# Conditioning weights read by row blocks, and the beta and alpha product behind the first projection

## What was changed

The conditioning's shift and scale weights are read as eight chunks of 128 rows and 2048 columns (one run of 8 KB per row) into eight slots with nothing ahead of them to wait for. Each chunk is multiplied by its 128 values of silu(c), four column tiles of 512 columns, all accumulated in one bank; one copy and four small products make the columns. Behind five chunks TensorE does eight more products of the identity with itself; it waits for the early constants (identity, ones, and a new fold matrix) behind chunk 0 and for the squares of x behind chunk 3. The beta and alpha weights (with 24 columns of zeros per block) are loaded behind the eight chunks, and their product runs on four column tiles behind k0; its fold and transpose run behind k1. The first half of k0 takes over the waits for h.

```diff
-        order = "c0 c1 c2 c3 k0 k1 q0 q1 v0 v1 ...
+        order = "k0 k1 q0 q1 v0 v1 ...
...
-        units, UNIT_OF = [], {}
+        units, UNIT_OF = [("ada", k) for k in range(KD)], {}
...
+        SLOT_OF = [i if i < KD else (i - KD) % MIX_RING for i in range(NU)]
...
+            if kind == "ada":
+                return A["w_ada"][c * P:(c + 1) * P, 0:2 * D]
...
-            act.dma_start(cst[:, 0:2 * P], A["cst"][:, 0:2 * P]).then_inc(s["const_in"], 16)
+            act.dma_start(cst[:, 0:EARLY], A["cst"][:, 0:EARLY]).then_inc(s["const_in"], 16)
...
-            for q in range(4):
-                turn_done("c", q)
-                act.activation(rows[:, q * 512:(q + 1) * 512], bank("c", q), ACT.Copy).then_inc(s["a_read"], 1)
-                if q == 1:
-                    act.wait_ge(s["ssx_e"], 1)
-                    act.activation(rmsb, rmsb, ACT.Sqrt).then_inc(s["rt_x"], 1)
+            act.wait_ge(s["ssx_e"], 1)
+            act.activation(rmsb, rmsb, ACT.Sqrt).then_inc(s["rt_x"], 1)
+            act.wait_ge(s["ada_k"], KD)
+            act.activation(rows[:, 0:512], B[1][:, :], ACT.Copy).then_inc(s["ada_a"], 1)
...
+            def warm(n):
+
+                for _ in range(n):
+                    pe.matmul(B[5][:, 0:P], ident, ident, start=True, stop=True)
+
+            def ada_chunk(k):
+
+                pe.wait_ge(landed[SLOT_OF[k]], 16)
+                for q in range(4):
+                    ins = pe.matmul(B[1][32 * q:32 * q + 32, :], sil3[:, k, :], slot(SLOT_OF[k])[:, q * 512:(q + 1) * 512],
+                                    start=(k == 0), stop=(k == KD - 1), tile_position=(0, 32 * q))
+                ins.then_inc(s["ada_k"], 1)
 
             pe.wait_ge(s["silu_c"], 1)
-            for q in range(4):
-                ada_pair(f"c{q}")
-                if q == 0:
-
+            for k in range(KD):
+                ada_chunk(k)
+                if k == 0:
                     pe.wait_ge(s["const_in"], 16)
+                if k == 3:
                     pe.wait_ge(s["sq_x"], 1)
                     sum8(B[7][:, 0:S], lambda k: ones, lambda k: gv[0][:, k * S:(k + 1) * S]).then_inc(s["ss_x"], 1)
-                if q:
-                    shift_scale_columns(q - 1)
-            shift_scale_columns(3)
-
-            pe.wait_ge(s["wba_in"], 16)
-            w8 = wba[:, :].rearrange("p (k n) -> p k n", k=KD)
-            for k in range(KD):
-                pe.wait_ge(s["h_ok"], k + 1)
-                ins = pe.matmul(B[7][0:8, 0:S], w8[:, k, :], hTk[:, k, :], start=(k == 0), stop=(k == KD - 1))
-            ins.then_inc(s["ba_ps"], 1)
+                elif k < KD - 1:
+                    warm(8)
+            pe.wait_ge(s["ada_a"], 1)
+            pick = ident.rearrange("p (q x) -> p q x", x=32)[:, :, 0]
+            for b in range(4):
+                out_cols = B[6][:, 0:16].rearrange("p (q b) -> p b q", b=4)[:, b, :]
+                ins = pe.matmul(out_cols, rows[:, b * P:(b + 1) * P], pick, start=True, stop=True)
+            ins.then_inc(s["col_ps"], 1)
+
+            def beta_alpha():
+
+                pe.wait_ge(s["wba_in"], 16)
+                w8 = wba.rearrange("p (k n) -> p k n", k=KD)
+                for k in range(KD):
+                    q = k % 4
+                    ins = pe.matmul(B[7][32 * q:32 * q + 32, 0:S], w8[:, k, :], hTk[:, k, :], start=(k < 4), stop=(k >= 4),
+                                    tile_position=(0, 32 * q))
+                ins.then_inc(s["ba_ps"], 1)
...
-            project("k0")
+            w = unit(UNIT_OF["k0"])
+            for k in range(KD):
+                pe.wait_ge(s["h_ok"], k + 1)
+                pe.matmul(B[USE["k0"] % 2][:, 0:S], w[:, k, 0:P], hTk[:, k, :], start=(k == 0), stop=(k == KD - 1))
+            project("k0", (1,))
+            beta_alpha()
+            project("k1")
             pe.wait_ge(s["ba_sb"], 1)
             for t in range(NT):
-                ins = pe.matmul(B[7][:, 256 + 8 * t:264 + 8 * t], baT[:, t * P:(t + 1) * P], ident[0:8, 0:8], start=True, stop=True)
+                ins = pe.matmul(B[7][:, 256 + 8 * t:264 + 8 * t], baT[:, t * P:(t + 1) * P], const("fold"), start=True, stop=True)
             ins.then_inc(s["bat_ps"], 1)
-            project("k1")
             project("q0")
```

More of the change, by code:

```diff
@@ L48 @@
 MIX_RING = 6
+EARLY = 2 * P + 8
 CONST = {}
 _at = 0
-for _name, _n in (("ident", 128), ("ones", 128), ("tri", 128), ("blockones", 128), ("firsthalf", 128),
+for _name, _n in (("ident", 128), ("ones", 128), ("fold", 8), ("tri", 128), ("blockones", 128), ("firsthalf", 128),
                   ("secondhalf", 128), ("decaymask", 128), ("strict", 128), ("level", 6 * 128), ("level1t", 128),
@@ L73, in shape_constants @@
     put("ones", np.ones((P, P), np.float32))
+    put("fold", (i % 32 == np.arange(8)[None, :]).astype(np.float32))
     put("tri", ((i <= j) & same).astype(np.float32))
@@ L125, in build @@
         col = sb("col", [P, 8 + 16 + 48 + 1 + 8 + 8])
-        wba = sb("wba", [P, KD * 8])
         wrt = sb("wrt", [P, KD * NE])
@@ L155, in build @@
         silc = prob[:, 1280:1536]
+        wba = prob[:, 1024:1280]
         uu, wT, vn, otok = DT, LT, T, kbg
@@ L178, in build @@
         mx = small(152, 16)
-        baT = sm[0:8, 168:168 + S]
+        baT = small(168, S)
         rmsb = small(168, S)
@@ L209, in build @@
         names = """const_in x_in small_in col_in wba_in x2_in rows_in modb_in bdn_in silu_c zeros sq_x ss_x ssx_e rt_x col_ps h_ok
-            ada_half row_v proj conv ract a_read sq_k ss_ps ss_e rtn qk_n ba_ps ba_sb bat_ps ax axe g_ok cum_ps
+            ada_k ada_a row_v proj conv ract a_read sq_k ss_ps ss_e rtn qk_n ba_ps ba_sb bat_ps ax axe g_ok cum_ps
             cum_a cum_v tr_ps ktok gcb_ps dt_v dt_a egb_a bb_ps kk_ps lt_v qk_v l_ps t1_v a_ps m_v x_ps tt_v
@@ L219, in build @@
         used = [sem(f"used{i}") for i in range(UPE)]
-        order = "c0 c1 c2 c3 k0 k1 q0 q1 v0 v1 z0 z1 mq0 r0 mq1 mk0 r1 mk1 M0 r2 mv0 M1 r3 mv1 M2 r4 g0 M3 r5 g1 M4 r6 g2"
+        order = "k0 k1 q0 q1 v0 v1 z0 z1 mq0 r0 mq1 mk0 r1 mk1 M0 r2 mv0 M1 r3 mv1 M2 r4 g0 M3 r5 g1 M4 r6 g2"
         order += " M5 r7 g3 s0 g4 t0 o0 M6 s1 g5 t1 o1 M7 s2 g6 t2 o2 s3 g7 t3 o3"
@@ L230, in build @@
         IN_COLS = {"q": 0, "k": 512, "v": 1024, "z": 1536, "mq": 2056, "mk": 2568, "mv": 3080, "g": 3592}
-        units, UNIT_OF = [], {}
+        units, UNIT_OF = [("ada", k) for k in range(KD)], {}
         for name in order:
             kind, n = name[:-1], int(name[-1])
-            if kind in IN_COLS or kind in "cr":
+            if kind in IN_COLS or kind == "r":
                 UNIT_OF[name] = len(units)
@@ L237, in build @@
                 units.append(("in", IN_COLS[kind] + n * BLK))
-            elif kind in "cr":
-                first = (2 * D if kind == "r" else 0) + 2 * n * BLK
-                units += [("ada" if kind == "c" else "row", first), ("ada" if kind == "c" else "row", first + BLK)]
+            elif kind == "r":
+                first = 2 * D + 2 * n * BLK
+                units += [("row", first), ("row", first + BLK)]
         BR0 = len(units)
@@ L245, in build @@
         NU = len(units)
-        assert NU % MIX_RING == 0
-        ROUNDS = NU // MIX_RING
+        SLOT_OF = [i if i < KD else (i - KD) % MIX_RING for i in range(NU)]
+        COUNT_OF = [SLOT_OF[:i + 1].count(SLOT_OF[i]) for i in range(NU)]
+        LAST_IN = {s: i for i, s in enumerate(SLOT_OF)}
         def reader(name):
@@ L265, in landed_count @@
         def landed_count(g):
-            return 16 * (g // RING + 1) + (16 * ROUNDS if g % RING < MIX_RING else 0)
+            return 16 * (g // RING + 1) + 16 * SLOT_OF.count(g % RING)
         def unit_source(i):
@@ L272, in unit_source @@
                 return A["w_br_a" if kind == "bra" else "w_br_b"][:, c:c + 512].rearrange("(k p) n -> p k n", p=P)
-            w = A[{"ada": "w_ada", "row": "w_ada", "in": "w_in", "o": "w_o"}[kind]]
+            if kind == "ada":
+                return A["w_ada"][c * P:(c + 1) * P, 0:2 * D]
+            w = A[{"row": "w_ada", "in": "w_in", "o": "w_o"}[kind]]
             return w[:, c:c + BLK].rearrange("(k p) n -> p k n", p=P)
@@ L284, in wait_used @@
                 engine.wait_ge(s["mix_ps"], i - O0 + 1)
+            elif kind == "ada":
+                engine.wait_ge(s["ada_k"], i + 1)
             else:
                 name = max((n for n in UNIT_OF if UNIT_OF[n] <= i), key=UNIT_OF.get)
[L287 to L290, removed]
+                engine.wait_ge(s["proj"], turns(name))
         block = ctx.enter_context(nc.Block())
@@ L321, in _ @@
                         load(0, g)
[L322 to L327, removed]
+                if COUNT_OF[i] > 1:
+                    wait_used(sp, max(u for u in range(i) if SLOT_OF[u] == SLOT_OF[i]))
+                v = slot(SLOT_OF[i])
+                if units[i][0] != "ada":
+                    v = v.rearrange("p (k n) -> p k n", k=4 if units[i][0][:2] == "br" else KD)
```

(23 more changed lines are left out.)

## The program it belongs to

```python
mod = silu(c) @ W_ada + b_ada          # (1, 1024) @ (1024, 6 * 1024)
shift_m, scale_m, gate_m, shift_f, scale_f, gate_f = split(mod, 6)
h = rmsnorm(x, g_pre_mix) * (1 + scale_m) + shift_m
proj = h @ w_in                        # q, k, v, z (512 columns each), beta, alpha (4 each), ...
beta = sigmoid(proj_beta)
g = -exp(a_log) * softplus(proj_alpha + dt_bias)
# gated delta rule and block attention, merged and projected: x = x + gate_m * rmsnorm(mixer_out)
# top 4 of 32 experts per token, SwiGLU:                      x = x + gate_f * rmsnorm(moe_out)
```

## The kernel as it stood

| what | before |
| --- | --- |
| median of 3 runs | 1336.07 us (1335.48 to 1336.6) |
| profiled execution: its time, its span | 1337.23 us, 1335.0 us |
| TensorE matmuls busy | 1289.7 us, 97% |
| VectorE, ScalarE busy | 424.8 us (32%), 296.3 us (22%) |
| DMA moved | 468.63 MB, mean 351 GB/s |
| conditioning products (L1231), 0 to 60 us | 11.8 us busy, 18.6 us idle before them |
| column products (L1241), 0 to 60 us | 6.3 us busy |
| beta and alpha product (L1261) | 5.8 us busy |

### Its profile

How to read it: one execution, slowest core, us unless ns; L and a number is a source line. 1 busy time by engine, 2 the same in 40 slices (tenths; PEclk the granted TensorE clock), 3 DMA queues, 4 the chain that set the end, 5 groups by cost and what they waited for, 6 DMA issues and landing times.

```text
span 1335.0 us, 20966 instructions
## 1 busy us (share of the span) xinstructions
PE 1289.7 (97%) x7962; PEld 657.1 (49%) x7963; DVE 424.8 (32%) x1098; ACT 296.3 (22%) x471; POOL 9.3 (1%) x20
## 2 busy tenths in 40 slices
PE   4999999999999999999999999999999999999886
PEld 2689888888734333433433433433433343343232
DVE  1377997332612311311321221221131131132113
ACT  2162002411312221221221221212122122122112
POOL 0010000000000000000000000000000000000000
PEclk9899999999899999999999999999999999999999
DMA  9866579177499999999999999569999999999996
GB/s 309 272 204 210 160 251 305 43 286 262 205 371 417 417 416 417 418 418 418 419 418 418 418 417 417 236 274 418 418 418 391 417 417 417 417 419 417 419 416 242
DMA packets 130702, 468.63 MB, mean 351 GB/s; under 512 B 8800, under 2 KB 61168, under 8 KB 97776
## 3 DMA queue, kind: packets, MB, share of 16 engines
q1 hardware_dynamic: 127408, 460.39, 87.4%
q0 software_dynamic: 1648, 6.60, 1.4%
q10 hardware_dynamic: 1616, 1.23, 0.4%
HBM read 467.13 MB, written 1.05 MB: 351 GB/s over the span
## 4 chain that ended last, share of the span: by engine, by line
PE 78%; SPq 11%; DMA 6%; DVE 4%; issue 1%; ACT 1%; DVEq 0%; ACTq 0%
PE bank L1615 32%; PE bank L1648 16%; SPq L314 10%; PE bank L1209 9%; PE bank L1598 4%; PE bank L1583 4%; PE bank L1629 2%; PE bank L1519 2%; DMA ring<-in_w_ada 2%; DMA ring<-in_w_gu 2%; PE bank L1488 2%; DMA ring<-in_w_in 2%; DVE rows L768 1%; PE bank L1638 1%; PE bank L1261 0%
## 5 line engine op out<-in xcount | busy, mean ns | idle before, releaser
L1615 PE MATMUL bank<-ring,oT 128*64 128x512 f32 x1584 | 349.0, 593 | 7.9 <-DMA ring<-in_w_gu 7.9
L1154 DVE COPY gates<-bank 128x512 f32<-128x512 f32 x37 | 25.6, 692 | 646.4 <-PE bank L1615 646.4
L1615 PEld LDWEIGHTS bank<-ring,oT 128*64 128x64 f32 x1584 | 112.3, 137 | 238.6 <-issue 216.6
L1648 PE MATMUL bank<-ring,oT 128*64 128x512 f32 x864 | 191.4, 595 | 0.0
L1209 PE MATMUL bank<-hT,ring 128*128 128x256 f32 x640 | 142.4, 380 | 0.9 <-DMA ring<-in_w_in 0.9
L1209 PEld LDWEIGHTS bank<-hT,ring 128*128 128x128 f32 x640 | 120.2, 190 | 20.4 <-issue 4.8
L607 ACT ACTIVATE gates<-bank 128x512 f32<-128x512 f32 x37 | 22.1, 597 | 457.4 <-PE bank L1615 457.4
L1648 PEld LDWEIGHTS bank<-ring,oT 128*64 128x64 f32 x864 | 59.6, 137 | 112.4 <-issue 107.9
L1598 PE MATMUL bank<-gates 64*128 64x512 f32 x304 | 75.5, 615 | 0.7 <-ACT gates L616 0.7
L1583 PEld LDWEIGHTS bank<-cst,qkv 128*128 128x128 bf16 x1824 | 56.1, 99 | 31.1 <-issue 31.1
L616 ACT ACTIVATE gates<-bank 128x512 f32<-128x512 f32 x37 | 22.1, 597 | 204.9 <-PE bank L1648 204.9
(11 more groups left out here) (318 smaller groups left out, 1140.9 us busy)
## 6 DMA issues: line engine op xcount, KB each, us to landing
ring<-in_w_gu SPq DMA_DIRECT2D x170, 1024.0 KB, 18.9
ring<-in_w_down SPq DMA_DIRECT2D x88, 1024.0 KB, 21.9
ring<-in_w_ada SPq DMA_DIRECT2D x24, 1024.0 KB, 7.8
ring<-in_w_in SPq DMA_DIRECT2D x22, 1024.0 KB, 9.5
mod<-in_w_gu SPq DMA_DIRECT2D x22, 1024.0 KB, 19.9
hT<-in_w_gu SPq DMA_DIRECT2D x21, 1024.0 KB, 20.0
rows<-in_w_gu SPq DMA_DIRECT2D x21, 1024.0 KB, 18.4
mod<-in_w_down SPq DMA_DIRECT2D x20, 1024.0 KB, 20.0
```

The costliest lines, as they stand in the source:

```text
L1615: ins = pe.matmul(B[n][64 * half:64 * half + 64, :], xg[:, u * SLOTS:(u + 1) * SLOTS], w[:, half * F + n * 512:half * F + (n + 1) * 512], ...
L1648: ins = pe.matmul(B[2][64 * half:64 * half + 64, :], actT[:, f * SLOTS:(f + 1) * SLOTS], w[:, (f % 2) * D + half * 512:(f % 2) * D + (half ...
```

## Measured

Run time went up by 0.9%.

| what | before | after |
| --- | --- | --- |
| median, 4 runs each | 1335.78 us | 1348.11 us (1347.65 to 1348.66) |
| ratio | | 1.009, 95% interval 1.0078 to 1.0102 |
| profiled execution: span | 1335.0 us | 1346.5 us |
| TensorE matmuls busy | 1289.7 us | 1292.6 us |
| k1 starts on the chain | 55.12 us | 64.82 us |

A forecast was written before the change was run, and what follows sets the result against it. Conditioning loads bound the first 55 us, then TensorE paces. Constants near 27 us, 24 of TensorE work, a 3 us gap and 8 for k0 and tiles put k1 near 62, 6 to 7 later: 1342 us, 8 in 10 between 1331 and 1347.

The forecast's parts named there:

- Path and propagation: First 55 us: the chain ends on the conditioning loads; a shift at k1 passes to the end in full.
- The queues: Loads at the start: queues alternate packet by packet, x gets about a ninth of the bytes, constants land near 27 us.
- some 350: Conditioning loads before the change: GB/s at which their bytes moved, against a possible 418 after it.
- TensorE behind the constants: After the early constants: seven chunks, eight sums of squares and five warming blocks take about 24 us, to 51.
- The gap from there to h: Between that TensorE work and h: 4.5 us becomes about 3, as fewer column products run.
- The step that failed: From h to k1: k0 and the column tiles take 8 us, k1 starts near 62, some 6 to 7 us later.
- The other side: Start: x and constants land by 11 us, chunks done near 30, k1 near 41.5, time 1323 us; chance of faster 0.21.

## Review

### Why the prediction was right in direction and too small

The kernel became 12.3 us slower. The main cause has two halves. First, the 8 KB packets of the conditioning weights take turns, one for one, with the 1 KB packets of x, so x and the constants queued behind it landed at about 27 us instead of 11. Second, TensorE does not go past its first chunk without these constants, and 25.0 us of its work stood behind them, 13.7 of it warming products that the kernel before did not have. Laying x out in 8 KB runs, and nothing else, took the kernel from 1348.1 to 1334.5 us; leaving out the warming products, and nothing else, to 1334.8; both together to 1325.6, 10.9 us faster than the kernel before beside it. So either half alone uses up most of that gain, and the two together make the loss.

- Path and propagation. Predicted: the first 55 us of the kernel before end on the conditioning loads, and a shift at k1 reaches the end in full. Held as far as the first expert job: the shift was 10.1 us at q0, 10.4 at the product with w_o and 10.35 at the first expert job. It was 11.5 in the spans and 12.3 in the medians.
- The queues. Predicted: packet by packet, x as long as all the chunks, the constants near 27 us. Held: 149 packets against 149 in 3 us (1.09 and 0.15 MB), constants at 27.24 us; the chunks themselves had landed by 26.6. The "some 350" GB/s for the loads before is not in the slices that the prediction points to (309 in the first); the trace has 348 from 15 to 35 us.
- TensorE behind the constants. Predicted: about 24 us, to 51; measured 24.97 us, to 52.25. The sum came close by luck, as two misses cancel: the prediction counted five warming blocks of 2.5 us, and there are six (the one behind chunk 0 was missed), the first of 3.78 and five of 1.98 us, 13.68 in all instead of 12.5. The chunks took 7.63 us instead of 7, the sums 3.65 instead of 4.0.
- The gap from there to h. Predicted 3 us, measured 2.74.
- The step that failed: "k0 and the tiles take 8, so k1 starts near 62", "some 6 to 7 us later". k0's first half took 5.38 us instead of the 3.5 that the 8 us allow; with the second half (3.45) and the column tiles (1.00) it is 9.83. The mean granted clock in that first half was 0.68, between the two levels of 1.2 and 2.4 GHz. Before it TensorE had worked 1.06 us out of 2.7, while ScalarE and VectorE made h. Why the clock fell is open: with x in 8 KB runs the same gap stood before k0, and its first half took 3.69 us at a clock of 1.00. So k1 began at 64.82. The prediction also closed its own sum too low: 62 less 55.1, and the 0.5 us of products moved behind k1, are 7.4 us, while its 1342 is 5.9 above the 1336.07 it started from. Of the 6.4 us by which the forecast fell short, 1.5 are this closing, 2.7 the later start of q0 (1.8 of them k0, about 1 the work behind the constants), and 2.2 came behind q0.
- The rest of the miss, 10.35 us at the first expert job against 12.3 in the medians. About 1.1 us comes in the expert stage (the last weights' load starts 11.5 us later), which was not traced to a cause. The other 0.9 is the choice of executions: the profiled one of the kernel before took 1337.23 us, 1.4 over its median, the profiled one after 0.6 over its own. Where the kernel before lost its 1.4 us is not shown. The kernel with only the beta and alpha product moved, whose conditioning loads are those of before, worked on its last conditioning unit 1.7 us earlier (33.49 against 35.19 us), which suggests that these landings vary between executions.
- The other side. "x and the constants land by 11 us as before ... the time is 1323 us". With x and the constants loaded ahead of the chunks, TensorE began at 11.29 us, and the time was 1333.9, not 1323: the prediction's 30 us for the end of the chunks left out part of TensorE's own work, which ended at 37.07. Its own 24 us of work, begun at 11, would have given 35. The landing of large packets sets the path only when the warming products are gone too (27.80 us, and 1325.6 in all).

What stays open: the second part of the change alone, the beta and alpha product moved behind k0, shortens the path by 3.2 us in its trace, but its time against the kernel before was 0.9997 (0.9986 to 1.0008). The router stage took 1.6 us longer in that execution, at a granted clock of 0.82 instead of 0.86; whether the shift causes that was not tried. Nor was it tried which of the two late loads, x or the constants, is worth how much alone.

### What to carry to other kernels

Longer runs on one queue took bandwidth here from another queue with short ones: where the turn is one packet each, count packets and not bytes, and give small loads that the path needs early a place ahead in the same queue, or runs of the same length. Products that keep TensorE busy are free only in time that it would have waited; with a wait in front of them, they move behind it and onto the path. Even with the early start they cost some 9 us here (1334.5 against 1325.6): k1 began at 50.35 us with them and at 43.42 without. Two costs can each look like the whole cause when either one is taken away: run both edits together before naming one.

### What the runs showed of the hardware that was not expected

- The first block of warming products after 15.7 us without work took 3.78 us, the later ones 1.98, while the row of that stretch (27 to 32 us) gives a granted clock of 1.00. In the kernel before, the products of one conditioning unit took 1.94 us at 15.80 and 1.07 at 24.93, both in stretches with a granted clock of 1.00, and 1.94 at 35.19 in one with 0.50. At the beginning of the span the profile's clock doesn't show the low level that the durations do.
- The same gap of some 2.7 us before h, with 1.06 us of products in it, was followed by a first half of k0 of 5.38 us after the change (granted clock 0.68), 5.38 without the warming products, 5.36 with x and the constants loaded ahead of the chunks, and 3.69 with x in 8 KB runs (granted clock 1.00). The warming products alone did not decide it; what did is open.
- After the change ScalarE took 2.85 us to issue the 2 KB load of a_log behind x, before 1.29, and its table load began at 8.06 instead of 4.20 us; the first chunk waited for ScalarE and was multiplied at 9.62 us. Beside the same chunks, but with x in 8 KB runs, the issue took 0.66 us: the short runs of x ahead of it in the same queue have to be there too. Here the wait for the constants covered it.
